# Moving low parts of weights between VectorE and POOL at the end of the second mixer

### Which function is being tuned?

```python
def reference(x, ...):
    for i in range(DEPTH):                      # DEPTH = 2
        g = norm_gain[i]
        h = swiglu(rmsnorm(x, g[0]), ffn_w_gate[i, 0], ffn_w_up[i, 0], ffn_w_down[i, 0])
        x = x + MACARON_WEIGHT * rmsnorm(h, g[1])
        h = rmsnorm(x, g[2])
        j = i // N_MIXERS
        if i % N_MIXERS == 0:
            h = gla_mixer(h, gla_w_in[j], ...)
        else:
            h = ssd_mixer(h, ssd_w_in[j], ..., ssd_w_out[j])   # ends with y @ w_out, w_out 2048 x 1024
        x = x + rmsnorm(h, g[3])
        h = swiglu(rmsnorm(x, g[4]), ffn_w_gate[i, 1], ffn_w_up[i, 1], ffn_w_down[i, 1])
        x = x + MACARON_WEIGHT * rmsnorm(h, g[5])
    return x
```

### Which lines change?

On POOL, ahead of its work behind the second mixer: the low part of the second half of output unit 6 (1,024 columns), that of the whole of unit 7 (2,048 columns), and that of the third gate quarter, which VectorE made before. VectorE leaves these out, and where it made the second half of unit 7 it makes the low part of the first gate quarter, which it made later before. A new semaphore, `out_half`, tells POOL that VectorE has made the first half of unit 6. For the first mixer nothing changes.

```diff
@@ -245,6 +245,7 @@
         dve_step = sem("dve_step")
 
         y_half = sem("y_half")
+        out_half = sem("out_half")
         sq_post, sq_pre, sq_eps, sq_half = sem("sq_post"), sem("sq_pre"), sem("sq_eps"), sem("sq_half")
         root_post, root_pre = sem("root_post"), sem("root_pre")
         sqrt_ready = sem("sqrt_ready")
@@ -512,13 +513,32 @@
                                        in1=hb[:, 1, hs].rearrange("p (h o) -> p h o", o=1).broadcast_to([P, HPG, HD]),
                                        op=ALU.mult).then_inc(tok_mul, 1)
 
+            def out_low(slot, c):
+                return pool.tensor_tensor(ws[:, slot, 1, c], raw[:, slot, c], ws[:, slot, 0, c].bitcast(F32), op=ALU.subtract)
+
+            def quarter_low(q):
+
+                c = slice(q * QW, (q + 1) * QW)
+                pool.tensor_tensor(ws[:, 0:2, 1, c], raw[:, 0:2, c], ws[:, 0:2, 0, c].bitcast(F32),
+                                   op=ALU.subtract).then_inc(gu_lo, 1)
+
             for b in range(NPH):
+                if b > 0 and PHASES[b - 1][0] == "ssd":
+                    n0 = first_use(b - 1)
+                    slot, count = out_unit(SSD_G - 2, SSD_G, n0)
+                    pool.wait_ge(hi_done[slot], count + 1)
+                    pool.wait_ge(out_half, 1)
+                    out_low(slot, slice(D, 2 * D)).then_inc(lo_done[slot], 1)
+                    slot, count = out_unit(SSD_G - 1, SSD_G, n0)
+                    pool.wait_ge(hi_done[slot], count + 1)
+                    out_low(slot, slice(0, 2 * D)).then_inc(lo_done[slot], 1)
+                    pool.wait_ge(gu_hi, gate_units_before(b) * NQ + NQ - 1)
+                    pool.wait_ge(gu_lo, gate_units_before(b) * NQ + NQ - 2)
+                    quarter_low(NQ - 2)
                 if b > 0 and PHASES[b - 1][0] != "ffn":
-                    unit, quarter = gate_units_before(b), slice((NQ - 1) * QW, NQ * QW)
-                    pool.wait_ge(gu_hi, unit * NQ + NQ)
+                    pool.wait_ge(gu_hi, gate_units_before(b) * NQ + NQ)
                     pool.wait_ge(x_ready, 4 * (b - 1) + 2)
-                    pool.tensor_tensor(ws[:, 0:2, 1, quarter], raw[:, 0:2, quarter], ws[:, 0:2, 0, quarter].bitcast(F32),
-                                       op=ALU.subtract).then_inc(gu_lo, 1)
+                    quarter_low(NQ - 1)
                 if b > 0:
                     pool.wait_ge(post_read, 4 * b)
                     pool.dma_start(gpost[:, :], gain_row(2 * b + 1)).then_inc(gpost_in, 16)
@@ -1205,7 +1225,7 @@
                     return
                 after_mixer = b < NPH and PHASES[b - 1][0] != "ffn"
                 gained(b, 0, 0)
-                if after_mixer:
+                if after_mixer and PHASES[b - 1][0] == "gla":
                     gate_up_lo(gate_units_before(b), NQ - 2)
                 gained(b, 0, 1)
                 post_root(b, 0)
@@ -1539,8 +1559,6 @@
                                 lo(SLOT_P3, g + n0[SLOT_P3])
                                 x_convolved(state_copied)
                             else:
-                                if tail:
-                                    lo_half(*out_unit(n - 2, n, n0), 1)
                                 state_copied()
                             if tail:
                                 transposed(C)
@@ -1616,20 +1634,20 @@
                     if first and ssd:
                         norm(g, tail)
                     if ssd and ahead:
-                        lo_half(*out_unit(g - 1, n, n0), 0)
-                    if ssd and tail:
-                        lo_half(*out_unit(n - 1, n, n0), 0)
+                        slot, count = out_unit(g - 1, n, n0)
+                        dve.wait_ge(hi_done[slot], count + 1)
+                        low_part(slot, slice(0, D)).then_inc(out_half, 1)
                     if scan and not (first and ssd) and not second:
                         norm(g, ahead or tail)
                     if ssd and tail:
-                        lo_half(*out_unit(n - 1, n, n0), 1)
+                        gate_up_lo(gate_units_before(ph + 1), 0)
                     if first and ssd:
                         dve.wait_ge(p2_out, c0 + 2)
                         convolution(g, 2)
                     if scan and proj and not ahead and not (ssd and first):
                         lo(*out_unit(g - 1, n, n0))
                     if not scan:
-                        for q in range(0 if ssd else 1, NQ - 2):
+                        for q in range(1, NQ - 2):
                             gate_up_lo(gate_units_before(ph + 1), q)
 
 
```

### Where does the old version spend its time?

One profiled execution on the slowest core, in us unless ns is written; L12 is line 12 of the kernel. 1 busy time (PEld: TensorE's weight loads), 2 busy tenths in 40 slices (PEclk: granted clock), 3 DMA queues, 4 the chain that ended last, 5 costly groups with the idle time before them and its releaser, 6 DMA issues. The chain is left out here.

```text
span 1099.1 us, 16307 instructions
## 1 busy us (share of the span) xinstructions
PE 1087.9 (99%) x5831; PEld 930.5 (85%) x5831; DVE 725.6 (66%) x1160; ACT 635.4 (58%) x998; POOL 59.3 (5%) x83
## 2 busy tenths in 40 slices
PE   9999999999999999999999999999999999999997
PEld 7888888899888888888888888899999988888886
DVE  5755555786686555558555546899998998545543
ACT  7544445784675444457444446687777797444442
POOL 3000000000010000000000000142111110000000
PEclk9999999999999999999999999999999999999999
DMA  9865545375357555555656534585545536656521
GB/s 293 313 206 177 192 153 149 103 233 187 118 192 246 192 192 168 174 191 190 217 176 202 189 121 130 168 276 185 178 153 154 174 113 237 222 166 216 173 94 38
DMA packets 162878, 199.26 MB, mean 181 GB/s; under 512 B 6372, under 2 KB 145856, under 8 KB 162832
## 3 DMA queue, kind: packets, MB, share of 16 engines
q1 hardware_dynamic: 160288, 190.86, 53.7%
q0 software_dynamic: 2384, 7.72, 2.1%
q10 hardware_dynamic: 160, 0.08, 0.0%
HBM read 197.56 MB, written 1.08 MB: 181 GB/s over the span
## 5 line engine op out<-in xcount | busy, mean ns | idle before, releaser
L1672 PE MATMUL ps<-ws,xT 128*128 128x512 f32 x1968 | 455.2, 390 | 0.4 <-DVE ws L1176 0.4
L1672 PEld LDWEIGHTS ps<-ws,xT 128*128 128x128 f32 x1968 | 368.9, 188 | 76.9 <-DVE ws L1176 0.6
L1708 PE MATMUL ps<-ws,hT 128*128 128x512 f32 x1320 | 324.2, 395 | 0.0
L1176 DVE TENSOR_TENSOR ws<-raw,ws 128x1024 fp32r<-128x1024 f32 x182 | 221.1, 1223 | 116.3 <-ACT ws L642 116.3
L1708 PEld LDWEIGHTS ps<-ws,hT 128*128 128x128 f32 x1320 | 243.3, 188 | 50.4 <-issue 1.1
L642 ACT ACTIVATE ws<-raw 128x1024 fp32r<-128x1024 f32 x183 | 192.2, 1060 | 147.1 <-PE ps L1672 139.2
L1083 DVE TENSOR_TENSOR ws<-raw,ws 128x2048 fp32r<-128x2048 f32 (+1 forms) x88 | 197.5, 2246 | 79.0 <-ACT ws L556 78.9
L556 ACT ACTIVATE ws<-raw 128x2048 fp32r<-128x2048 f32 x83 | 158.0, 1914 | 48.8 <-PE ps L1708 48.8
L1762 PE MATMUL ps<-xT,ws 128*128 128x256 f32 x960 | 119.2, 284 | 0.0
L1762 PEld LDWEIGHTS ps<-xT,ws 128*128 128x128 f32 x960 | 116.5, 192 | 0.5 <-issue 0.3
L1189 DVE TENSOR_TENSOR hT<-ps,hT 128x256 fp32r<-128x256 f32 x88 | 33.6, 419 | 84.1 <-ACT hT L652 84.0
(11 more groups left out here) (245 smaller groups left out, 671.6 us busy)
## 6 DMA issues: line engine op xcount, KB each, us to landing
raw<-in_ffn_w_down SPq DMA_DIRECT2D x88, 512.0 KB, 4.4
raw<-in_ffn_w_gate SPq DMA_DIRECT2D x86, 512.0 KB, 4.0
raw<-in_ffn_w_up SPq DMA_DIRECT2D x86, 512.0 KB, 5.0
raw<-in_ssd_w_in SPq DMA_DIRECT2D x48, 512.0 KB, 4.8
raw<-in_gla_w_in SPq DMA_DIRECT2D x24, 512.0 KB, 4.7
raw<-in_ssd_w_out SPq DMA_DIRECT2D x16, 512.0 KB, 4.4
raw<-in_gla_w_out SPq DMA_DIRECT2D x8, 512.0 KB, 4.7
exps<-cs_rows POOLq DMA_DIRECT2D x8, 512.0 KB, 5.0
```

Source lines behind the costliest of these rows:

```text
L1176: dve.tensor_tensor(ws[:, 0:2, 1, c], raw[:, 0:2, c], ws[:, 0:2, 0, c].bitcast(F32), ALU.subtract).then_inc(gu_lo, 1)
L1672: mm = pe.matmul(ps[:, bank + t, :].rearrange("p (s n) -> p s n", s=2), xT[:, k, a, t * P:(t + 1) * P], ws[:, 0:2, b, k * UW:(k + 1) * UW] ...
L1708: mm = pe.matmul(ps[:, 2 * t + n, :], hT[:, par, j, a, t * P:(t + 1) * P], ws[:, slot, b, off:off + 512], start=(first and j + a + b == 0) ...
```

### How long did it take before?

| | |
|---|---|
| time, median of 3 runs | 1100.84 us (1100.73 to 1102.15) |
| the profiled execution's own time | 1100.83 us |
| its span in the profile | 1099.1 us |
| TensorE (PE) busy | 1087.9 us, 99% |
| VectorE (DVE) busy | 725.6 us, 66% |
| ScalarE (ACT) busy | 635.4 us, 58% |
| GpSimd (POOL) busy | 59.3 us, 5% |
| granted TensorE clock, mean | 0.998 |

### Faster or slower?

The edit cost 0.73% of the run time.

The kernel became slower: 1109.39 us (median of 4, 1107.13 to 1110.41) against 1101.04 us before (median of 4, 1100.73 to 1102.15). The ratio is 1.0073, with a 95% interval of 1.0062 to 1.0085.

What follows compares the result with a forecast made beforehand. TensorE was taken to bound the kernel, waiting for VectorE at `wm` and `xres`. The terms summed as 1100.8 + 7.0 - 1.0 - 0.1 = 1106.7 us; the stated forecast was 1106.5 us, range 1099.8 to 1108.5.

Steps and rivals of the forecast that it cites:

- The term: Before the `wm` weight loads: VectorE gets one instruction between two of POOL's, so `wm` ends some 7 us late, plus 7.0 us.
- When both work in SBUF: The condition under which POOL and VectorE seem to exclude each other, instruction by instruction; basis of the plus 7.0 us.
- the sum: 1100.8 + 7.0 for late `wm` - 1.0 at `xres` - 0.1 for output quarters = 1106.7 us.
- The gain: At the first half of the new `xres` [rows 2]: most of TensorE's 1.19 us wait goes, minus 1.0 us.
- The output quarters: Taken from VectorE where TensorE is fed, the first gate quarter filling one's place: minus 0.1 us at most.
- The rival: At `wm`: POOL's subtraction does not hold VectorE, both small gains stay, 1099.6 us; within 0.2% had chance 0.21.

### Why the direction was right and the loss was larger than forecast

The forecast was 1106.5 us with a range up to 1108.5; measured were 1109.39 us, outside it.

**The main cause of the slowdown: POOL's two long subtractions lock VectorE out while TensorE needs VectorE.** The prediction read from undisturbed and disturbed lengths of VectorE's steps that POOL and VectorE exclude each other by whole instructions when both work in SBUF, and put 7.0 us on it. The trace after shows 6.3 us of the 8.35 us by which the kernel became slower: a two-column step of 0.16 us took 2.30 us, one `yn` product of 0.34 us took 4.55 us, each ending as a POOL subtraction ended, and TensorE waited 5.98 us for `yn`. Two experiments show that it goes by instruction: with the longer subtraction back on VectorE, TensorE was 2.16 us late; with the same bytes cut into twelve POOL instructions, 2.5 us. The term was 0.7 us too large for two reasons of about equal size. POOL's 2,048 columns took 4.50 us and not 4.8, and POOL ended at 894.8 rather than 895.3. And the two-column step was done by then and the first `yn` product all but done, so `wm` started 0.34 us behind POOL's end, where undisturbed it starts 0.73 us behind the start of the two-column step. "When both work in SBUF" was also too wide: steps with one input of one column a partition ran inside POOL's subtraction in 0.15 us, as ever. None of those stood in the stretch that the sum was about. The Trainium skill, page "SBUF — State Buffer", section "SBUF: two separate sides", says of the ports that the two engines share that the one that starts first gets them "for the whole instruction", and names VectorE's instructions with two SBUF inputs and those in a two-port mode; this trace agrees, with 2.30 and 4.55 us.

**The step that failed: the sum had no term for what a wait of 6 us does to TensorE's clock.** It went straight from "`wm` ends 7 us late" to "plus 7.0 us" on the time, for 1106.7 us in sum (the forecast says 1106.5). TensorE ran dry at 889.1 us, its granted clock fell to 0.50 (1.2 GHz) at about 892, and its work after the wait ran at that level from 895.09 until past 898: its sixteen `wm` matmuls took 2.73 us instead of 2.00, and 1.1 us was lost in the profiled execution. The other three timed runs have spans 2.0 to 3.3 us longer, at a mean clock of 0.994 instead of 0.996; that points to more of the same, though no trace of them is kept. With TensorE kept busy by matmuls of zeros in the wait, the clock stayed at 1.00 and the time was 1107.20 us, 2.2 us below the kernel after and inside the range. The Trainium skill, page "TensorE: Matmul & The Clock Gate", section "HAM oscillation — how this bites in real kernels", tells of a kernel whose waits for data throttle TensorE again, so that the next burst of matmuls starts cold; the trace agrees, with the clock at 0.50 behind the wait.

**The gain was sized rightly.** The prediction gave 1.0 us for the third gate quarter leaving VectorE's queue ahead of `xres`. TensorE's wait there fell from 1.19 to 0.21 us. It needed the rest of the change, though: with the gate quarter alone on POOL, its subtraction came later and stretched a VectorE step of 0.22 us to 0.91 us, and TensorE's wait was 0.91 us; the time, 1100.50 against 1100.91 us, is not clearly different.

**The output quarters brought nothing,** where the prediction allowed 0.1 us. From the first matmul of unit 6 to the first of unit 7 TensorE took 6.26 us in both kernels (892.37 to 898.63 before, 899.68 to 905.94 after). VectorE's 3.7 us on these quarters were hidden behind TensorE's own work, so taking them away gained nothing there.

**The rival,** that POOL's long subtraction shares SBUF with VectorE without holding it up, had 1099.6 us and is refuted by the 2.30 and 4.55 us.

In sum for the profiled execution, from the spans' difference of 6.3 us: plus 6.3 for the lock-out, plus 1.1 for the clock, minus 1.0 at `xres`, and 0.1 by which it was ahead before the change acts. The timed median is 8.35 us above before. The 2 us between are put down to the clock, by the spans of the runs (1105.4 us at 0.996, 1107.4 to 1108.7 us at 0.994); together with the 1.1 us that makes some 3 us. The runs with TensorE kept busy agree roughly: their median time is 2.2 us lower and their median span 2.95 us lower, and the difference between these two is open.

Open is when exactly a short wait takes the clock down. With only 1,024 columns of the output work on POOL the mean clock was 0.996 in five of nine runs and 0.999 or 1.000 in four. With that work in twelve pieces the clock fell to 0.50 at about 892.5 us although no wait of TensorE's there was longer than 1.39 us, and that one had not yet ended.

### What carries over to other kernels?

An idle engine is not a free one: before work goes to POOL, look at what VectorE does in SBUF in just that stretch, and how much of it TensorE waits for. POOL's subtraction held VectorE's steps with two inputs in SBUF until it ended, however small they were, and a `yn` product with one input of 256 columns as well. So put such work where VectorE reads PSUM or idles, or cut it: twelve pieces made TensorE 2.5 us late where two made it 6.3. And price a new TensorE wait of some microseconds above its length, for the work behind it may run at half the clock: here 6.3 us of lateness cost about 9.3 us, the 8.35 us of the median and the 1.0 us gained at `xres`.

### What did the runs show of the hardware?

- Size does not protect a step with two inputs in SBUF. Held were a step of one column a partition (0.91 us instead of 0.22) and one of two columns (2.30 instead of 0.16). Held too were, with one input, a `yn` product of 256 columns (4.55 instead of 0.34) and, beside POOL's `xdt` product in the kernel before, a step of two columns (0.71 instead of 0.16). Not held were steps with one input of one column: 0.15 us at 909.43 in the kernel after, 0.21 and 0.15 us with the third gate quarter alone on POOL. Steps that read PSUM were not held either: VectorE's product of `ps` and `gpost`, which ran while POOL subtracted from 907.98 to 910.38 us, took its usual 0.69 us.
- Between two POOL instructions that follow at once, VectorE got in one instruction, the two-column step, which ended at 890.36; the `yn` product that started at 890.39 was held until 894.94. With POOL's output work in twelve pieces the price was about 0.5 us for each VectorE instruction.
- The kernel with only 1,024 columns of the output work on POOL is some 2.5 us apart between executions on one chip, with the mean clock (spans of 1100.8 to 1101.7 us at 0.999 or 1.000, of 1103.3 to 1103.9 us at 0.996), where a wait of TensorE's of some 2 us stands in it; the kernel before, without that wait, has spans of 1098.9 to 1100.6 us.
